# Interleaved query tiles in a differential attention stage, with transposes eight steps ahead

**Profile.** One profiled execution on the slowest core, in us unless ns is written; L12 is line 12 of the kernel. 1 busy time (PEld: TensorE's weight loads), 2 busy tenths in 40 slices (PEclk: granted clock), 3 DMA queues, 4 the chain that ended last, 5 costly groups with the idle time before them and its releaser, 6 DMA issues. The chain is left out here.

```text
span 2935.9 us, 40373 instructions
## 1 busy us (share of the span) xinstructions
PE 2852.3 (97%) x15644; PEld 2526.9 (86%) x15644; DVE 1211.7 (41%) x2188; ACT 862.7 (29%) x1746; POOL 839.3 (29%) x943
## 2 busy tenths in 40 slices
PE   8999999999999999999999999988999999999997
PEld 8878777889989998998888788866899889989996
DVE  2155854732222222228413678753542222222226
ACT  2153241322211221223101378653332112211222
POOL 2112261521211111115212277632532111211124
PEclk9999999999999999999999999999999999999999
DMA  4111316111111111111232445384211111111101
GB/s 132 58 29 47 118 57 218 37 58 44 43 43 43 43 43 43 43 44 37 79 124 93 145 133 158 131 313 145 63 51 51 43 36 43 43 43 43 43 29 65
DMA packets 207282, 223.92 MB, mean 76 GB/s; under 512 B 42912, under 2 KB 151712, under 8 KB 207152
## 3 DMA queue, kind: packets, MB, share of 16 engines
q1 hardware_dynamic: 207152, 222.16, 23.4%
HBM read 184.90 MB, written 37.22 MB: 76 GB/s over the span
## 5 line engine op out<-in xcount | busy, mean ns | idle before, releaser
L875 POOL TENSOR_TENSOR wsplit<-raw,wsplit 128x1024 fp32r<-128x1024 f32 x188 | 451.9, 2406 | 1690.4 <-ACT wsplit L1131 1634.9
L1552 PE MATMUL ps<-xt,wsplit 128*128 128x384 f32 x5184 | 906.0, 335 | 1.4 <-DVE xt L2054 1.4
L1552 PEld LDWEIGHTS ps<-xt,wsplit 128*128 128x128 f32 x5184 | 900.5, 188 | 3.1 <-DVE xt L2054 1.8
L1750 PE MATMUL ps<-wsplit,hT 128*128 128x512 f32 x3456 | 787.4, 389 | 0.0
L1750 PEld LDWEIGHTS ps<-wsplit,hT 128*128 128x128 f32 x3456 | 648.4, 188 | 133.8
L1569 PE MATMUL ps<-wsplit,xt 128*128 128x512 f32 x2160 | 498.3, 391 | 2.5 <-DVE xt L2054 2.5
L1569 PEld LDWEIGHTS ps<-wsplit,xt 128*128 128x128 f32 x2160 | 404.8, 188 | 92.7 <-issue 6.5
L1131 ACT ACTIVATE wsplit<-raw 128x1024 fp32r<-128x1024 f32 x184 | 193.9, 1054 | 876.5 <-PE ps L1750 609.5
L2284 DVE TENSOR_TENSOR x_res<-x_res,ps 128x512 f32<-128x512 f32 x252 | 172.8, 686 | 435.0 <-PE ps L1750 435.0
L2336 DVE TENSOR_SCALAR hsq<-ps 128x384 f32<-128x384 f32 x192 | 107.0, 557 | 537.1 <-PE ps L1552 537.1
L1275 ACT ACTIVATE hsq<-hsq 128x384 f32<-128x384 f32 x192 | 101.1, 527 | 547.7 <-DVE hsq L2336 547.7
(11 more groups left out here) (198 smaller groups left out, 2475.0 us busy)
## 6 DMA issues: line engine op xcount, KB each, us to landing
raw<-in_w_up SPq DMA_DIRECT2D x64, 512.0 KB, 4.0
raw<-in_w_down SPq DMA_DIRECT2D x64, 512.0 KB, 3.6
Kc<-in_cache_k SPq DMA_DIRECT2D x7, 2048.0 KB, 11.0
Vc<-in_cache_v SPq DMA_DIRECT2D x7, 2048.0 KB, 9.7
raw<-in_w_in_a SPq DMA_DIRECT2D x24, 512.0 KB, 4.0
out<-kvs SPq DMA_DIRECT2D x36, 256.0 KB, 2.0
raw<-in_w_kv SPq DMA_DIRECT2D x16, 512.0 KB, 5.3
kqd<-out SPq DMA_DIRECT2D x64, 128.0 KB, 2.7
```

What stands on the lines that cost most here:

```text
L875: nc.gpsimd.tensor_tensor(wsplit[:, slot, 1, :], raw[:, slot, :], wsplit[:, slot, 0, :].bitcast(F32), ALU.subtract).then_inc(lo_done, 1)
L1552: last = nc.tensor.matmul(ps[0:M, b, 0:GW], st, xt[:, ng, c, k, :], start=(k == 0 and i == 0), stop=(k == KT - 1 and i == 2))
L1750: last = nc.tensor.matmul(ps[:, (v + t) % 6, :], hT[:, a, 2 * kp + k, tok:tok + P], wsplit[:, q, b, k * 512:(k + 1) * 512], start=(kp == 0 ...
```

**Old kernel.**

| what | value |
| --- | --- |
| time, median of 3 runs (lowest to highest) | 2937.6 us (2936.32 to 2938.42) |
| profiled execution, and its span | 2937.73 us, 2935.9 us |
| PE / DVE / ACT / POOL busy | 97% / 41% / 29% / 29% |
| 1720 to 1760 us (attention): PE, DVE, ACT, POOL busy | 37.83, 30.18, 30.90, 31.14 of 40 us |
| 1900 to 2000 us (sample stage): the same | 80.31, 48.34, 53.48, 35.39 of 100 us |
| 1640 to 2110 us, PE waits for combined weights (DVE L2549) | 12.7 us in 24 waits |
| the same, for exponentials (ACT L1418) | 4.3 us in 11 waits |
| the same, for copied cache keys (ACT L1451) | 18.1 us in 14 waits |
| load of keys (`kqd<-out`), issue to landing | 2.7 us median, four issues for a pair |

**Computes.**

```python
def diff_attn_prompt(q, k, v, lam):            # 8 heads, Q_BLOCK = 128
    for i in range(T // Q_BLOCK):              # 8 query tiles; tile i sees i+1 key tiles
        s = jnp.einsum('bqhcd,bkhcd->bhcqk', q[:, qs:qe], k[:, :qe])      # two key maps c
        p = jax.nn.softmax(jnp.where(mask, s, -jnp.inf), axis=-1)
        a = p[:, :, 0] - lam * p[:, :, 1]
        outs.append(jnp.einsum('bhqk,bkhv->bqhv', a, v[:, :qe]))

def diff_attn_sample(q, k_new, v_new, cache_k, cache_v, lam):  # 8 streams, 512 cached keys each
    s = jnp.concatenate([q @ cache_k, q @ k_new]); p = softmax(s)
    a = p[:, :, 0] - lam * p[:, :, 1]
    return a @ concatenate([cache_v, v_new])
# then rms_norm * g_norm * (1 - lambda_init), @ w_o, layer norm, MLP, layer norm
```

**Change tried.** The order of a head's query tiles becomes 0, 4, 1, 5, 2, 6, 3, 7. As tile 4 is the second one, all eight transposes of the next head must be ready at its start, and they are made eight steps ahead, one for each step; before, it was five. Both score products of a step now stand in front of the transposed weights. The PSUM banks of the transposed weights follow the new order: ACT copies those of the tiles 0 to 3. In the last steps SyncE stores before it issues the cache loads. In the sample stage the scaling of the output weights by the norm's gain goes from ACT to DVE, and the norm's parts come one round later. The halves of the attended tiles are transposed in another order, and the last layer norm's biases and stores are reordered.

```diff
+    ORDER = (0, 4, 1, 5, 2, 6, 3, 7)
+
+    def query_tile(s):
+        return ORDER[s % PT]
...
+            parts = [(s % 2, range(i + 1))] if i < 4 else [(0, range(4)), (1, range(4, i + 1))]
...
     def prepared_at(s):
 
-        if s < 1:
-            return range(2 * s + 6, 2 * s + 8)
-        return range(s + 5, min(s + 6, 8 * H_B)) if s >= 3 else ()
+        if s < 0:
+            return range(FIRST_PREPARED, 8)
+        return range(s + 8, min(s + 9, 8 * H_B))
...
+            out_o(s)
+            if s == STEPS - 2:
 
                 sp.wait_ge(s_full, 2 * STEPS)
                 keys_in(2)
                 cached_values_in(1)
-            out_o(s)
             if s % 2 == 0 and 6 + s // 2 < 4 * H_B:
                 pair_in(6 + s // 2)
...
@@ PE, and alike on ACT and DVE @@
             if s + 1 < STEPS:
                 scores(s + 1, 0)
+            if s + 1 < STEPS:
+                scores(s + 1, 1)
             if 0 <= s - 1 < STEPS:
                 weights(s - 1)
-            if s + 1 < STEPS:
-                scores(s + 1, 1)
...
@@ ACT, sample stage @@
-            nc.scalar.mul(src, src, gcol).then_inc(raw_scaled, 1)
...
@@ DVE, sample stage @@
+            if 3 <= w < 7:
+                scale_piece(w - 3)
+            elif 9 <= w < 13:
+                scale_piece(w - 5)
...
@@ DVE, last norm @@
                         if nh == 1 and outer:
+                            bias(n, t - GROUP, done=last_done)
+                            shift(n * TILES + t)
                             if t % GROUP:
                                 gain_bias(t - 1)
-                            shift(n * TILES + t)
```

More of the change, by code:

```diff
@@ L421, in encoder_step, with weight_banks @@
     G_MLP[1] = G_O2 + 8
+    ORDER = (0, 4, 1, 5, 2, 6, 3, 7)
+    def query_tile(s):
+        return ORDER[s % PT]
+    def weight_banks():
+        table, used = [], [0, 0]
+        for s in range(H_B * PT):
+            i = query_tile(s)
+            parts = [(s % 2, range(i + 1))] if i < 4 else [(0, range(4)), (1, range(4, i + 1))]
+            table.append([(bank, tiles, used[bank]) for bank, tiles in parts])
+            for bank, _ in parts:
+                used[bank] += 1
+        return table
+    A_BANKS = weight_banks()
     def a_banks(s):
[L426 to L429, removed]
+        return A_BANKS[s]
     STEPS = H_B * PT
@@ L527, in GATED_BANK, with attended_turn @@
         return (4 if t < GROUP else 6) + half
+    def attended_turn(t, half):
+        return GROUP * half + t if t < GROUP else 2 * t + half
     def attended_bank(t, half):
-        return (4, 5, 0, 1, 2, 7)[2 * t + half] if t < GROUP else 6 + half
+        return (0, 1, 2, 4, 5, 7)[attended_turn(t, half)] if t < GROUP else 6 + half
+    ATTENDED = sorted(((t, half) for t in range(TILES) for half in range(2)), key=lambda e: attended_turn(*e))
     def quarter_use():
@@ L745, in out_o @@
             sp.wait_ge(out_normed, s + 1)
-            h, i = s // PT, s % PT
+            h, i = s // PT, query_tile(s)
             sp.dma_start(o_scr[i, :, h * P:(h + 1) * P], osb[:, s % 2, :]).then_inc(o_out[s % 2], 16)
@@ L800, in _ @@
                 keys_in(1)
-            if s == STEPS - 3:
+            out_o(s)
+            if s == STEPS - 2:
                 sp.wait_ge(s_full, 2 * STEPS)
@@ L858, in _ @@
         mlp_loads(1, NFC - 1)
-        for t in range(2 * GROUP):
+        for t in range(GROUP):
             sp.wait_ge(ln_done, 3 * TILES + t + 1)
             sp.dma_start(y_dst[t], X[:, t, :]).then_inc(y_out, 16)
-        for t in range(2 * GROUP, TILES):
-            sp.wait_ge(last_done, t - 2 * GROUP + 1)
+        for t in (3, 4, 6, 5, 7, 8):
+            sp.wait_ge(last_done, (3, 4, 6, 5, 7, 8).index(t) + 1)
+            if t < 2 * GROUP:
+                sp.dma_start(y_dst[t], X[:, t, :]).then_inc(y_out, 16)
+                continue
             sp.dma_start(y_dst[t][:, 0:DVE_COLS], X[:, t, 0:DVE_COLS]).then_inc(y_out, 16)
-            sp.wait_ge(ln_done, 3 * TILES + t + 1)
+            sp.wait_ge(ln_done, 3 * TILES + GROUP + t - 2 * GROUP + 1)
             sp.dma_start(y_dst[t][:, DVE_COLS:D], X[:, t, DVE_COLS:D]).then_inc(y_out, 16)
@@ L1105, in _ @@
         coefficient(0)
-        for w in range(2 * STREAMS + 2):
+        for w in range(2 * STREAMS + 3):
             if 1 <= w < 2 * STREAMS - 1:
@@ L1116, in _ @@
                 split_lo_piece(w - 8)
-            if w >= 2:
-                sample_rstd(w - 2)
+            if w >= 3:
+                sample_rstd(w - 3)
         for j in range(4):
@@ L1375, in split_hi_piece @@
             if n % pieces == 0:
-                act.wait_ge(raw_in[slot], 16 * (g // 4 + 1))
                 act.wait_ge(cache_turned, 8)
@@ L1405, in exponentials @@
         def exponentials(s, c):
-            w = (s % PT + 1) * P
+            w = (query_tile(s) + 1) * P
             act.wait_ge(min_done, 2 * s + c + 1)
@@ L1459, in _ @@
                 exponentials(s + 1, 0)
+            if s + 1 < STEPS:
+                exponentials(s + 1, 1)
             if 0 <= s - 1 < STEPS:
                 weights_out(s - 1)
-            if s + 1 < STEPS:
-                exponentials(s + 1, 1)
             if s == STEPS + 1:
@@ L1511, in _ @@
             weights2(w)
+            if w >= 2:
+                sample_square(w - 2)
             if 4 <= w < 8:
@@ L1515, in _ @@
                 split_hi_piece(w - 6)
-            if w >= 2:
-                sample_square(w - 2)
         for w in (2 * STREAMS - 2, 2 * STREAMS - 1):
             sample_square(w)
-        for t in range(TILES):
-            for half in range(2):
-                transposed_hi(TU_O2 + 2 * t + half, XTR[0], t, half, attended_bank(t, half))
+        for t, half in ATTENDED:
+            transposed_hi(TU_O2 + attended_turn(t, half), XTR[0], t, half, attended_bank(t, half))
         for j in range(4):
@@ L1786, in next_tiles @@
             def next_tiles(step):
-                if step % 4 == 0:
+                if lay == 1 and step in (0, 2):
+                    pe.wait_ge(t_free, uses + GROUP * (step // 2 + 1))
+                elif step % 4 == 0:
                     pe.wait_ge(t_free, uses + 2 * GROUP * (step // 4 + 1))
-                elif step < 8:
+                if step % 4 and step < 8:
                     tile(step // 4 * GROUP + step % 4 + GROUP - 1)
@@ L1794, in product_norm @@
             else:
-                for t in range(GROUP):
-                    tile(t)
+                for half in range(2):
+                    for t in range(GROUP):
+                        tile(t, (half,))
             product(g, use, xt_in, before=next_tiles)
@@ L1903, in values @@
         def values(s):
-            h, i = s // PT, s % PT
+            h, i = s // PT, query_tile(s)
             for bank, _, use in a_banks(s):
                 pe.wait_ge(a_free[bank], use + 1)
-            if i == 0:
+            if s % PT == 0:
                 pe.wait_ge(values_loaded[h % 3], 16 * (h // 3 + 1))
@@ L2032, in _, with attended_tile @@
         values2(2 * STREAMS - 1)
-        def attended_tile(t):
+        def attended_tile(t, halves=range(2)):
             pe.wait_ge(tile_in[t], 32)
-            for half in range(2):
-                u = TU_O2 + 2 * t + half
+            for half in halves:
+                u = TU_O2 + attended_turn(t, half)
                 if t >= GROUP:
@@ L2321, in shift, with bias @@
                                            rstd[:, i % 3:i % 3 + 1], ALU.mult, ALU.mult).then_inc(ln_nmr, 1)
-        def bias(n, t):
+        def bias(n, t, done=ln_done):
             dve.wait_ge(ln_gain, n * TILES + t + 1)
-            nc.vector.tensor_tensor(X[:, t, :], X[:, t, :], lng[:, 1, :], ALU.add).then_inc(ln_done, 1)
+            nc.vector.tensor_tensor(X[:, t, :], X[:, t, :], lng[:, 1, :], ALU.add).then_inc(done, 1)
         def biases(n, grp):
@@ L2442, in last_downs @@
                             normed_transposes(0)
-                        biases(n, grp - 1)
+                        if not outer:
+                            biases(n, grp - 1)
             downs(0, ALPHA)
@@ L2578, in _ @@
                 copy_sample(s - SAMPLE_TURN)
+            if s + 1 < STEPS:
+                minima(s + 1, 1)
             if 0 <= s - 1 < STEPS:
                 weights_out(s - 1)
-            if s + 1 < STEPS:
-                minima(s + 1, 1)
             if 0 <= s < STEPS:
@@ L2615, in outputs2, with scale_piece @@
             nc.vector.tensor_copy(oW[:, w, :], ps[:, 3, P:2 * P]).then_inc(smp_out, 1)
+        def scale_piece(n):
+            slot = (G_O2 + n // 2) % 4
+            cols = slice(n % 2 * 512, n % 2 * 512 + 512)
+            if n % 2 == 0:
+                dve.wait_ge(raw_in[slot], 16 * (G_O2 // 4 + 1))
+            src = raw[:, 2 + slot % 2, cols]
+            nc.vector.tensor_scalar(src, src, gcol, None, ALU.mult).then_inc(raw_scaled, 1)
         def sample_norm(w):
@@ L2633, in _ @@
                 cache_keys(w + 3)
-            if w >= 3:
```

(14 more changed lines are left out.)

**Forecast.** The prediction took a two-step loop through late key and query loads to bound the attention stage: about 25 intervals, each 4.65 us longer, add 116 us; 2937.6 + 116 - 9 gives 3045 us, range 3000 to 3080 us.

**Effect.** Run time went up by 6.3%.

The changed kernel took 3123.9 us (median of 4 runs, 3123.12 to 3124.54) against 2938.0 us, a ratio of 1.0633 with a 95% interval of 1.0617 to 1.0648. The change costs 186 us. The profiled execution has a span of 3122.1 us where 2935.9 us stood.

The account below looks back on a forecast made before the run.

Parts of the forecast that it names:

- The loop itself: Attention stage: transposes, scaling and late key and query loads close a loop over two steps, 11.8 us instead of 7.15 us.
- first term: Attention stage: from a round's transposes to the reciprocal needing the next step's exponentials, an estimated 4.6 us on average.
- The other terms: Attention stage, after the reciprocal: scaling 2.9 us, store issue 0.4 us, landing 3.6 us (queries) or 2.7 us (keys).
- Reciprocal to end of scaling: Attention stage: GpSimd's stretch from the reciprocal to the end of its output scaling, 2.9 us.
- Issue and landing: SyncE's issue behind the store 0.4 us; landing 3.6 us for queries, 2.7 us plus about 1.5 us for keys.
- the sample stage: Last steps' stores no longer sit behind 4 MB of cache loads; with shorter ScalarE rounds there, 9 us off.
- the tail: End of the kernel: its new order was taken to be worth a microsecond or less.
- The evened steps: Attention stage: alternating small and large query tiles removes at most the 17 us PE waits for weights and exponentials.
- the other side: Attention stage loads land in time because scaling comes earlier in its round; about 2915 us; chance of faster 0.09.

**Why the direction was right and the size wrong.**

**The main cause.** The 186 us come from loads of keys and queries that PE now needs three rounds earlier, while SyncE still issues them behind a store that waits for GpSimd's last operation of a step. With the load moved ahead of that store and one pair earlier, and nothing else altered, the kernel took 2946.7 us instead of 3123.9 us, and PE's waits for these loads fell from 132.7 us to 4.3 us. With only the transposes made eight steps ahead in the kernel before, it took 3112.8 us. Both ends agree: 177 of 186 us go away with the cause, and 175 us come with it alone.

**The loop itself was predicted rightly.** I said that from the transposes over scores, minima, exponentials, GpSimd's reciprocal and scaling, SyncE's issue and the landing a loop closes over two rounds, in 25 intervals. The chain after shows 25 intervals that end in scaling, issue and landing; in 22 the reciprocal leads to them, and in three PE's product with the values does.

**The step that failed is the size of its first term.** I took 4.6 us from a round's transposes to the reciprocal, and it measured 6.59 us. I had estimated it from rows at the full clock and carried it over to a kernel in which PE waits 4 to 6 us in every second round. There the clock did not stay: it averaged 0.78 between 1664 and 2049 us, against 1.00 in the attention stage before. The four transposes that took 0.60 us in mid stage before take 1.11 us, and two score matmuls of 512 columns take 0.85 us where they take 0.46 us at the full clock. This work lies on the loop, so the loss feeds on itself: the wait lowers the clock, and the low clock makes the next load later. In the kernel with its waits filled by spare transposes, rounds at the full clock took 5.36 us for this term with the widest tile, against 7.43 us, the mean over all rounds fell to 5.67 us, and the time fell to 3105.3 us although PE did more. The shortest rounds of each of the four kinds there average 5.0 us. By that, some 0.4 us of the missing 1.99 us were my estimate for the full clock, and some 1.6 us the clock. That run supports the second part but does not measure it in full, as it held the clock up in only part of the rounds. The Trainium skill, "TensorE: Matmul & The Clock Gate", section "HAM oscillation — how this bites in real kernels", describes this pattern, a wait for a DMA before each piece of work, after which the work starts at half rate every time; the trace agrees for 24 of the 26 starts behind these waits (1.07 to 1.12 us against 0.60 us) and not for two, which took 0.66 us.

**The other terms nearly held.** Reciprocal to end of scaling: 3.08 us against 2.9 us. The difference comes from twelve rounds of 3.5 to 3.7 us. In the longest of them a GpSimd operation of one column took 1.05 us instead of 0.19 us, as in one that ended at 1773.09 us, 0.05 us after a combination of 1024 columns on DVE (1771.76 to 1773.04). Issue and landing: 4.47 us against 4.3 us. In all 14.15 us stood where I said 11.8 us and where 7.15 us were before, so each interval cost 7.0 us and not 4.65 us: 25 x 7.0 = 175 us instead of 116 us. The remaining 17 us by which the attention stage ends later lie ahead of and behind these intervals: one wait of 4.3 us in the first round, for keys that used to be needed three rounds later, the rounds at low clock around it, and the longer last heads. So of the 79 us between my 3045 us and the measured 3123.9 us, 59 us are the intervals (25 x 2.35 us), 17 us the time around them for which my sum had no term, and 3.5 us what I had expected the sample stage and the tail to gain beyond what they did.

**The evened steps bring nothing.** I had counted no gain in the sum, but named up to 17 us as possible, and 2915 us as the other side. With the loads in time the kernel took 2946.7 us, 9 us slower than before, and its attention stage ended 14.0 us later. A head took 29.6 us instead of 28.6 us. Moving the transposed weights back between the score products changed what PE waited for (exponentials 12.5 to 4.4 us, combined weights 0 to 9.7 us) but not the time, 2949.0 us. Why a head with interleaved tiles is 1 us longer stays open. Its waits by the profile are as long as before, 10.7 against 10.9 us between 1684 and 1880 us, and PE's busy time by the profile is 27.8 against 26.9 us a head. Whether that is work or waiting hidden under the modelled ends of short matmuls is not shown.

**The sample stage** gained 7.5 us from the last matmul with values on, where I had 9 us with the tail; the tail itself did not gain (921.9 us against 919.9 us from the first output product on).

**What to carry to other kernels.**

When work is moved earlier, look up who issues its load and what that queue waits for just ahead of it: a store that hangs on the last operation of a step turns a prefetch into a loop, and putting the load ahead of the store gave back 153 us here, and 177 us with the load one pair earlier as well. When a prediction puts waits of some microseconds between bursts of TensorE work, price the burst at both clock levels, as a loop through TensorE gets longer by its own waits. Moving a load by doses tells whether a wait is for slack or for slow landings: with the load one round earlier 23 us of waits were left of 133 us, with three rounds one wait of 4.3 us, and the loads landed after the same 2.7 us (keys) and 3.5 to 3.8 us (queries).

**What the runs showed of the hardware.**

- PE at the lower of its two levels after waits of 4 to 6 us: 1.11 us for four 128x128 transposes against 0.60 us in mid stage at the full clock, and a granted clock of 0.74 to 0.84 in windows of 40 us that held two or three such waits. Idle pieces of at most 1.6 us, as in the attention stage before, left the clock at 1.00.
- Spare PE work in a wait can pay: 24 transposes of the identity (2.78 us) ahead of each of the waits from the seventh pair on made the whole kernel 19 us faster, 3105.3 against 3123.9 us.
- A one-column GpSimd operation took 1.05 us instead of 0.19 us while DVE combined 1024 columns from two operands in SBUF, and 0.84 to 0.89 us beside combinations of 768 columns; in each case it ended with the combination. Between 1684 and 2040 us of the changed kernel, 11 of these operations fell into such combinations and all ended 0.04 to 0.06 us behind them; two that began within 0.05 us of a combination's start took 0.19 us, as did the 39 clear of one. The Trainium skill, "GPSIMD Engine Reference", section "1. Specifications", states that GpSimd shares its SBUF interfaces with VectorE, with contention when a DVE instruction has two SBUF inputs; the trace fits that.
- A load of keys in four pieces of 128 KB costs SyncE 2.08 us of issue, and each piece lands 2.3 to 3.0 us after its own issue; as many queries in one piece of 512 KB cost 0.43 us of issue and land after 3.5 to 4.5 us. With the loads issued one round earlier the four-piece loads were late by 22.7 us in all, the others by 0.5 us.
